# Sliding attention: the value bank copied by ScalarE, outputs in the fourth unit, a third probability buffer, and GpSimd's row products paced by GEMV shares

### What does this kernel compute?

```python
mod = silu(c) @ w_ada + b_ada            # 1024 -> 6144; the last 4096 columns beside the attention
# sliding window, blocks of 128 queries against 256 keys
scores = where(valid, q_block @ k_band.T * HEAD_DIM ** -0.5, -inf)
mx = maximum(scores.max(-1), sink)
p = exp(scores - mx)
denom = p.sum(-1) + exp(sink - mx)
out = (p / denom) @ v_band
# gated delta rule, row products ahead of the scan
kb = k * beta; vb = v * beta
kbG = kb * exp(G); qg = q * exp(G)
k_dec = k * exp(g_last - G)
```

### What was edited?

ScalarE copies bank 6 to the output tile as soon as the values of a block are there, in the first unit of the next block; VectorE normalises that copy in SBUF, in the fourth unit. The probability buffers are three, so that the score step waits for the transposes of three units back. GpSimd makes kb and qg first, without the wait for the value columns, and each of the other twelve products waits for one GEMV share of VectorE, for which the even shares signal too.

```diff
--- before.py
+++ after.py
@@ -487,8 +487,7 @@
             for k in range(1, 4) if u % 2 == 0 else range(4, KD):
                 dve.drain()
                 mm = dve.scalar_tensor_tensor(acc, w[:, k, :], cact[:, k:k + 1], acc, ALU.mult, ALU.add)
-            if u % 2 == 1:
-                mm.then_inc(S("ada_acc"), 1)
+            mm.then_inc(S("ada_acc" if u % 2 else "ada_half"), 1)
 
         def dve_ada2(dve):
             nxt(dve, "ada_turned")
@@ -831,7 +830,7 @@
         kk = region(25680, 1024, "p (t g i e) -> p t g i e", t=NT, g=2, i=2)
         q_T = region(0, 2048, "p (j t) -> p j t", base=hflat, t=T)
         k_T = region(2048, 1024, "p (g t) -> p g t", base=hflat, t=T)
-        Pw = region(23616, 1024, "p (b i k) -> p b i k", b=2, i=2)
+        Pw = [region(at, 512, "p (i k) -> p i k", i=2) for at in (23616, 24128, 26192)]
         PwT = region(24656, 1024, "p (b i k) -> p b i k", b=2, i=2)
         TWO_PI = 2 * np.pi
         C1 = 6.28125
@@ -973,7 +972,7 @@
                 for i in range(2):
                     for b in range(span(n)[1] // P):
                         mm = pe.transpose(bank[4 + u % 2][:, (2 * i + b) * P:(2 * i + b + 1) * P],
-                                          Pw[:, u % 2, i, b * P:(b + 1) * P], ident)
+                                          Pw[u % 3][:, i, b * P:(b + 1) * P], ident)
                 mm.then_inc(S("w_p_turned"), 1)
 
             def values(u):
@@ -1009,19 +1008,19 @@
                 _, w = span(n)
                 c = slice(2 * u, 2 * u + 2)
                 nxt(dve, "w_scores")
-                if u >= 2:
+                if u >= 3:
                     nxt(dve, "w_p_turned")
                 for i in range(2):
-                    s = dve.scalar_tensor_tensor(Pw[:, u % 2, i, 0:w], bank[2 * (u % 2) + i][:, 0:w],
+                    s = dve.scalar_tensor_tensor(Pw[u % 3][:, i, 0:w], bank[2 * (u % 2) + i][:, 0:w],
                                                  w_ss[:, n, 2 * j + i:2 * j + i + 1], mask[:, 2 * P - w:2 * P], ALU.mult, ALU.add)
                 s.then_inc(S("w_s_taken"), 1)
                 dve.drain()
-                dve.tensor_reduce(w_mx[:, c], Pw[:, u % 2, :, 0:w], AX_X, ALU.max)
+                dve.tensor_reduce(w_mx[:, c], Pw[u % 3][:, :, 0:w], AX_X, ALU.max)
                 dve.drain()
                 dve.tensor_tensor(w_mx[:, c], w_mx[:, c], row("sinks")[:, 2 * j:2 * j + 2], ALU.max)
                 dve.drain()
                 dve.tensor_scalar(w_nmx[:, c], w_mx[:, c], -1.0, None, ALU.mult).then_inc(S("w_max"), 1)
-                if n >= 1 and j == 1:
+                if n >= 1 and j == 3:
                     outputs(dve, n - 1)
                 dve_ada2_part(dve, u)
             outputs(dve, NT - 1)
@@ -1029,16 +1028,14 @@
 
         def outputs(dve, n):
             c = slice(8 * n, 8 * n + 8)
-            dve.wait_ge(S("w_values"), 4 * (n + 1))
+            nxt(dve, "w_o_taken")
             dve.wait_ge(S("w_p"), 4 * (n + 1))
             dve.tensor_tensor(w_den[:, c], w_den[:, c], w_es[:, c], ALU.add)
             dve.drain()
             dve.reciprocal(w_es[:, c], w_den[:, c])
             dve.drain()
-            dve.tensor_tensor(mixed[:, n, 512:1024].rearrange("p (h e) -> p h e", e=HD),
-                              bank[6][:, :].rearrange("p (h e) -> p h e", e=HD),
-                              w_es[:, c].unsqueeze(2).broadcast_to([P, H, HD]), ALU.mult)\
-               .then_inc(S("w_o_taken"), 1)
+            o = mixed[:, n, 512:1024].rearrange("p (h e) -> p h e", e=HD)
+            dve.tensor_tensor(o, o, w_es[:, c].unsqueeze(2).broadcast_to([P, H, HD]), ALU.mult)
 
         def act_swa(act):
             def exps(u):
@@ -1048,7 +1045,7 @@
                 for i in range(2):
                     c = slice(2 * u + i, 2 * u + i + 1)
                     act.activation(w_es[:, c], row("sinks")[:, 2 * j + i:2 * j + i + 1], ACT.Exp, bias=w_nmx[:, c])
-                    act.activation(Pw[:, u % 2, i, 0:w], Pw[:, u % 2, i, 0:w], ACT.Exp, bias=w_nmx[:, c],
+                    act.activation(Pw[u % 3][:, i, 0:w], Pw[u % 3][:, i, 0:w], ACT.Exp, bias=w_nmx[:, c],
                                    accum_out=w_den[:, c])
                 act.drain().then_inc(S("w_p"), 1)
 
@@ -1062,12 +1059,19 @@
 
                 act.drain().then_inc(S("w_pT_ready"), 1)
 
+            def take(n):
+                act.wait_ge(S("w_values"), NPAIR * (n + 1))
+                act.activation(mixed[:, n, 512:1024], bank[6][:, :], ACT.Copy).then_inc(S("w_o_taken"), 1)
+
             exps(0)
             for u in range(len(UNITS)):
                 if u + 1 < len(UNITS):
                     exps(u + 1)
                 copy(u)
                 act_ada2(act, u)
+                if u % NPAIR == 0 and u:
+                    take(u // NPAIR - 1)
+            take(NT - 1)
 
 
 
@@ -1136,8 +1140,8 @@
             dve.drain()
             dve.scalar_tensor_tensor(g_g, g_s, -1.0, g_ea, ALU.mult, ALU.mult).then_inc(S("g_ready"), 1)
 
-        def scaled(e, dst, src, by):
-            for t in range(NT):
+        def scaled(e, dst, src, by, tiles=range(NT)):
+            for t in tiles:
                 i = e.tensor_tensor(dst[:, t, :].rearrange("p (h e) -> p h e", e=HD),
                                     src[:, t, :].rearrange("p (h e) -> p h e", e=HD),
                                     by[:, t, :].unsqueeze(2).broadcast_to([P, H, HD]), ALU.mult)
@@ -1163,16 +1167,19 @@
 
         def pool_gdn_prep(pool):
 
+            nxt(pool, "g_normed")
             nxt(pool, "g_beta")
+            scaled(pool, kb, kn, g_beta)
+            nxt(pool, "g_exps")
+            scaled(pool, qg, qn, g_expG)
             nxt(pool, "qkv_taken", 3 * NT)
-            scaled(pool, vb, vb, g_beta)
-            nxt(pool, "g_normed")
-            nxt(pool, "g_exps")
-            scaled(pool, kdec, kn, g_kdec)
-            scaled(pool, kb, kn, g_beta)
             pool.drain()
-            scaled(pool, kbG, kb, g_expG)
-            scaled(pool, qg, qn, g_expG)
+            u = 0
+            for dst, src, by in ((vb, vb, g_beta), (kbG, kb, g_expG), (kdec, kn, g_kdec)):
+                for t in range(NT):
+                    nxt(pool, "ada_acc" if u % 2 else "ada_half")
+                    scaled(pool, dst, src, by, (t,))
+                    u += 1
             pool.memset(state, 0.0)
             pool.memset(vnew, 0.0)
             pool.drain().then_inc(S("g_parts"), 1)
```

### What did one profiled run look like?

One profiled execution on the slowest core, in us unless ns is written; L12 is line 12 of the kernel. 1 busy time (PEld: TensorE's weight loads), 2 busy tenths in 40 slices (PEclk: granted clock), 3 DMA queues, 4 the chain that ended last, 5 costly groups with the idle time before them and its releaser, 6 DMA issues.

```text
span 2441.6 us, 31297 instructions
## 1 busy us (share of the span) xinstructions
PE 2299.5 (94%) x12483; PEld 1910.5 (78%) x12484; DVE 877.3 (36%) x1367; ACT 681.6 (28%) x1028; POOL 671.2 (27%) x281
## 2 busy tenths in 40 slices
PE   6997889987999999989999999999999998999998
PEld 5885568876789999968887877888866876888787
DVE  5287644445411111243322033332735524332302
ACT  3253324333100000132222132333325324222212
POOL 0323023422000000024343334333513432444432
PEclk7998889997999999999999999999999998999999
DMA  9214500003168988602322232223313222232222
GB/s 302 69 53 138 173 1 1 1 3 104 61 212 290 303 289 290 216 18 87 103 86 87 104 104 88 86 70 121 105 60 112 90 100 87 86 102 87 87 88 94
DMA packets 220360, 278.01 MB, mean 114 GB/s; under 512 B 9703, under 2 KB 199107, under 8 KB 220260
## 3 DMA queue, kind: packets, MB, share of 16 engines
q1 hardware_dynamic: 211744, 267.49, 33.4%
q10 hardware_dynamic: 7140, 4.87, 0.7%
q0 software_dynamic: 1376, 4.26, 0.5%
HBM read 272.36 MB, written 4.24 MB: 113 GB/s over the span
## 4 chain that ended last, share of the span: by engine, by line
PE 85%; DVE 6%; ACT 2%; issue 1%; SPq 1%; DMA 1%; DVEq 1%; ACTq 1%; POOL 0%; POOLq 0%
PE bank L2517 52%; PE bank L2153 10%; PE bank L2161 5%; PE bank L1601 2%; PE bank L451 1%; PE bank L1909 1%; PE bank L1594 1%; PE bank L3301 1%; PE bank L3320 1%; SPq L353 1%; DMA ring<-in_ffn_w_down 1%; PE bank L2944 1%; PE bank L1552 1%; DMA ring<-in_w_in 0%; PE bank L2924 0%
## 5 line engine op out<-in xcount | busy, mean ns | idle before, releaser
L2517 PE MATMUL bank<-hT_high_split,ring_split 128*128 128x512 f32 x2496 | 799.7, 400 | 3.6 <-DVEq L2631 3.0
L2517 PEld LDWEIGHTS bank<-hT_high_split,ring_split 128*128 128x128 f32 x2496 | 472.2, 189 | 117.5 <-DVEq L2631 3.8
L2517 PE MATMUL bank<-hT_split,ring_split 128*128 128x512 f32 x1248 | 493.3, 395 | 0.0
L2501 POOL TENSOR_TENSOR ring_split<-ring,ring_split 128x2048 fp32r<-128x2048 f32 x60 | 277.3, 4623 | 429.9 <-ACT ring_split L2486 429.9
L2486 ACT ACTIVATE ring_split<-ring 128x2048 fp32r<-128x2048 f32 x108 | 206.9, 1916 | 650.4 <-DMA ring<-in_ffn_w_down 196.4
L2517 PE MATMUL bank<-ring_split,hid_high_split 128*128 128x512 f32 x848 | 272.2, 401 | 10.2 <-DVE hid_low_split L2641 6.9
L2517 PEld LDWEIGHTS bank<-hT_split,ring_split 128*128 128x128 f32 x1248 | 236.2, 189 | 57.3 <-issue 0.2
L2857 POOL TENSOR_TENSOR ring_split<-ring,ring_split 128x2048 fp32r<-128x2048 f32 x40 | 189.7, 4743 | 329.5 <-ACT ring_split L2486 329.5
L2153 PE MATMUL bank<-arena,ring 128*128 x2048 | 236.1, 277 | 5.2 <-issue 5.2
L2153 PEld LDWEIGHTS bank<-arena,ring 128*128 128x128 f32 x2048 | 233.4, 194 | 5.4 <-issue 5.4
L2517 PE MATMUL bank<-ring_split,hid_low_split 128*128 128x512 f32 x576 | 216.4, 400 | 0.8 <-issue 0.8
(11 more groups left out here) (490 smaller groups left out, 2857.9 us busy)
## 6 DMA issues: line engine op xcount, KB each, us to landing
ring<-in_w_in SPq DMA_DIRECT2D x45, 1024.0 KB, 5.2
ring<-in_w_gate SPq DMA_DIRECT2D x32, 1024.0 KB, 5.7
ring<-in_w_up SPq DMA_DIRECT2D x32, 1024.0 KB, 8.2
ring<-in_w_down SPq DMA_DIRECT2D x32, 1024.0 KB, 7.6
ring<-in_ffn_w_gate SPq DMA_DIRECT2D x22, 1024.0 KB, 5.4
ring<-in_ffn_w_up SPq DMA_DIRECT2D x22, 1024.0 KB, 5.3
ring<-in_ffn_w_down SPq DMA_DIRECT2D x22, 1024.0 KB, 4.8
ring<-in_w_ada SPq DMA_DIRECT2D x16, 1024.0 KB, 6.7
```

The lines of the kernel that those rows point to most:

```text
L2501: pool.tensor_tensor(low(n), raw(n), high(n).bitcast(F32), ALU.subtract)\
L2517: mm = pe.matmul(dst, left[l], right[r], start=start and n == 0, stop=stop and n == 2)
```

### What were the times without the change?

| | before |
|---|---|
| median of 3 runs | 2441.24 us (2441.24 to 2442.61) |
| the profiled execution | 2443.43 us, span 2441.6 us |
| TensorE matmuls busy | 2299.5 us (94%) |
| VectorE busy | 877.3 us (36%) |
| ScalarE busy | 681.6 us (28%) |
| GpSimd busy | 671.2 us (27%) |
| attention stretch, 204 to 302 us | TensorE clock granted 0.76 to 0.86 of full speed |

### What did the forecast say?

Between 204 and 308 us, GpSimd's burst slowing VectorE and the wait at the output bank were taken as bounds. Gains of 9 + 19 less 6 us given back make 22 us: 2419 us, range 2411 to 2430.

### Did it help?

The kernel now needs 1.1% less time.

| | before | after |
|---|---|---|
| median | 2441.24 us (4 executions, 2437.65 to 2442.61) | 2414.77 us (4 executions) |
| ratio after to before | | 0.9887, 95% interval 0.9873 to 0.9901 |
| span of the profiled execution | 2441.6 us | 2411.6 us |
| attention stage (see below) | 110.47 us | 80.13 us |
| everything behind it | 2133.8 us | 2134.1 us |

By these medians the kernel became 27.8 us faster.

The account below looks back on a forecast made before the run.

Parts of the forecast that it names:

- 6.4 us, three times, 19 us: Sliding attention, output bank: a pair of units where VectorE waits for values takes 15.35 us against 8.92; 19 us gained.
- GpSimd's burst costs VectorE about 11 us up to the third unit, and TensorE about 9: Attention's first units: without the product burst VectorE reaches the third unit about 11 us sooner; TensorE keeps about 9.
- 6 us given back: Attention stretch: costs of the change, from engines jostling, products touching VectorE and a later last output, 6 us in the sum.
- Paced products against VectorE, 2 to 3 us: Attention units: twelve GpSimd products of 1.04 us each still touch VectorE, costing 2 to 3 us.
- The two engines jostling, 2 to 3 us: Blocks of four units: VectorE, near 18 us, needs about what TensorE needs (2 x 8.92), costing 2 to 3 us in all.
- The output copy at the end, 0.8 us: End of the attention: the last output becomes a copy and then a product, costing 0.8 us.

### Why was the prediction right?

The forecast was 2419 us with a range of 2411 to 2430. Measured were 2414.77 us as the median of all four executions and 2413.46 us as that of the three that lie together, from 2441.24. The two mechanisms, VectorE freed of GpSimd's burst and freed of the wait at the outputs, were those forecast. The sum, 22 us, was short of the 27.8 us measured; the term that failed is the 6 us that the change was to give back.

**The main cause of the gain.** VectorE no longer stands waiting for the last values of a block. Before, it waited for them in the second unit of the next block, 15.4 us in three waits, then made the output and a GEMV share and only then took the next scores; ScalarE waited for its maxima and TensorE for ScalarE's exponentials. Three pairs of units took about 15 us where undisturbed ones took 8.9. From the third unit's GEMV to the fifteenth's the kernel before took 71.25 us and the changed one 51.73. Of these 19.5 us, 11.2 are idle time of TensorE and 8.3 are its matmuls, which the waits had at a granted clock of 0.86 and which now run at 1.00. With the outputs alone put back into the second unit the kernel took 2434.98 us, 21.5 us more than the changed one, and the granted clock of this stretch was 0.85 again.

**Both halves of it are needed.** The forecast treated ScalarE's copy of the output bank and the move of VectorE's outputs to the fourth unit as one. With GpSimd's part (its products reordered and paced) in place they stand like this: neither, 2431.28 us; copy alone, 2434.98; move alone, 2428.48; both, 2413.46 us. The move alone has TensorE wait 9.9 us for the output bank, as VectorE frees it too late; the copy alone leaves VectorE waiting 16.6 us at the three changes of block and 6.5 at the end (15.4 and 6.3 in the kernel before). Each removes one end of the wait and leaves it on the other engine. By the medians the move alone gains 2.8 us; by the length of the attention stage (99.1 against 96.8 us) it loses 2.3, so nothing clear.

**Step: 6.4 us, three times, 19 us.** The forecast took the pair of units with the wait less a pair without it, 15.35 - 8.92 us. Right: from the third unit's GEMV to the fifteenth's the kernel lost 19.5 us. From the end of one GEMV to the end of the next, the three pairs gained 6.8, 6.4 and 7.0 us. As measured times were subtracted, the slow matmuls behind the wait (a GEMV of 5.44 against 3.54 us) were in the term, though the forecast named no clock.

**Step: GpSimd's burst costs VectorE about 11 us up to the third unit, and TensorE about 9.** The second half is right: the stretch up to the third unit's GEMV lost 9.8 us (28.27 to 18.44), and GpSimd's part alone made the kernel 10.3 us faster and its attention stage 13.6 us shorter. The first half was too high: VectorE begins the third unit's scores at 211.25 instead of 219.56 us, 8.3 us sooner, and the fourth's 10.0 us sooner (214.69 instead of 224.65). TensorE kept nearly all of that, where the forecast had it lose 2 us of 11; that the 9 came out is in part luck. With the new order but without the pacing the kernel took 2419.65 us, 6.2 us more than the changed one and 4.6 us less than with GpSimd's old order; so both the early start and the pacing carry that gain.

**Step: 6 us given back.** This term failed, and nearly all of the error is here: the trace shows little over 1 us of such costs.
- Paced products against VectorE, 2 to 3 us: nothing. They run beside the score step, whose pair of instructions takes 0.87 us with a product beside it or without one. Only GpSimd's last memset meets small VectorE steps (line 1022, 0.64 us in the chain instead of 0.17).
- The two engines jostling, 2 to 3 us: about 0.5. TensorE was busy 51.36 of the 51.73 us; of the pairs of units that had no wait before, two took 9.08 and 9.29 us instead of 8.92, and one 7.81 as before. VectorE sets the pace up to 256 us in the chain of waits, one block of four units in 17.8 us (from 236.33 to 254.09), which is just what TensorE needs for two undisturbed pairs (17.8 us).
- The output copy at the end, 0.8 us: it is there, with 0.6. From the end of the last values to the next stage it was 307.81 - 306.06 = 1.75 us before and is 277.53 - 275.14 = 2.39 us now. But the last GEMV in front of it took 3.54 instead of 5.25 us, and the stretch from the fifteenth unit's GEMV to the next stage became 1.0 us shorter (10.95 to 9.96).

**What the trace does not settle.** The attention stage, from VectorE's copy of z to the delta rule's first transposes, lost 30.3 us (110.5 to 80.1) in the two profiled executions, the medians differ by 27.8 us, and the stage was measured in one execution of each kernel. The rest of the program varied by 5.6 us between eight executions whose code there is the same; why, stays open.

**What carried nothing.** With two probability buffers instead of three the kernel took 2411.64 us and its attention stage 80.3 us, so the third buffer has no part in the gain.

### What carries over to other kernels?

When an engine in a ring of engines must wait for the last result of a round, move that step to where the result has long been there, and at the same time let another engine free the buffer early: here neither measure alone brought anything clear, and both together 17.8 us. An engine with spare time (ScalarE, 28 of 52 us) is the one for the early copy. Where a helper engine slows only some forms of another's instructions, pace it with a semaphore that the slowed engine raises just ahead of a form that doesn't mind.

### What did the runs show of the hardware?

Beside GpSimd's burst, VectorE's instructions fell in two classes. Slowed: the GEMV step with two SBUF tensors (0.48 to about 1.16 us), the 128x2 maximum of two SBUF tensors (0.16 to 0.81 us and up to 1.00), and the two forms of tensor_scalar out of SBUF, 128x2 (0.17 to 0.93 us) and 128x256 (0.35 to 1.21 us). Not slowed: the masked score step with one tensor in PSUM and one in SBUF (a pair in 0.60 us), the reduction over one SBUF tensor (0.42 us), and the copy out of PSUM (four in 2.49 us beside GpSimd, 2.48 without). The Trainium skill, page "SBUF — State Buffer", section "Who interferes with whom", says the same: a VectorE instruction with at most one SBUF input and outside the two-port modes doesn't contend with GpSimd, one with two SBUF inputs does when GpSimd reads SBUF. The trace agrees for the forms with two SBUF inputs, for the reduction and for the forms that read PSUM. The two forms of tensor_scalar have one SBUF input and were slowed all the same (0.17 to 0.93 and 0.35 to 1.21 us); the same section of the Trainium skill names tensor_scalar among the operations that can enter a two-port mode, and whether these did no run here shows.

GpSimd hardly paid for it: twenty products took 20.85 us in one burst (the kernel without the pacing) with nine such VectorE instructions among them, 1.04 us each as when they stood alone, and 21.56 us in the kernel before. Each slowed VectorE instruction paid 0.65 to 0.86 us, a 128x2 one as much as a 128x256 one, so here the cost went by the count of instructions and not by their size.

TensorE's granted clock fell with its waits. In the kernel without the copy, the windows before, during and after the wait of 5.17 us for the output bank are (columns as above, clock third from the end):

```profile
222.52:227.87 5.35, 5.35 (x29) 2.50 (x28) 4.69 (x11) 2.43 (x8) 1.64 (x2) 1.00 0.78 253
227.87:233.64 5.77, 0.60 (x5) 0.55 (x5) 4.93 (x15) 3.31 (x12) 1.04 (x1) 0.66 0.41 129
233.64:244.40 10.76, 10.76 (x37) 5.72 (x37) 5.52 (x13) 0.80 (x3) 2.08 (x2) 0.55 0.46 150
```

Behind the wait eight value matmuls took 1.94 us instead of 1.10, and the GEMV took 6.05 instead of 3.61 us. These two groups alone add 3.3 us to that wait, and an expectation that counted the waits alone came out short: 8 to 12 us for the kernel without the copy, which was 15.0 us slower. In the changed kernel, without such waits, 1.00 was granted through 51.73 us, the 2.4 GHz level. The Trainium skill, page "TensorE: Matmul & The Clock Gate", Part 1, describes the two levels, 1.2 GHz after idleness and 2.4 GHz when busy, and the trace agrees with it: 0.55 of full speed behind that wait, 1.00 where TensorE stayed busy.
